# A landing ring of 8 slots that grows to 12, 18 and 26 in regions that fall free, in a hybrid attention and recurrence layer on 8 cores

## The chip, the cores and the metric

One Trainium2 chip; the program runs on all 8 of its cores at once, without any exchange between them. Each core computes 64 of the 512 tokens' outputs. The metric is the device time in microseconds of the slowest core, median over runs.

## What is computed

One decoder layer, float32, batch 1, 512 tokens, width 2048, and a final norm:

```
h = rmsnorm(x, norm_g)
q, k, v, f, z_attn, x_lru, z_lru = split(h @ w_in)           # w_in 2048 x 7176
attn = softmax(q k^T / sqrt(128) + cumsum of log forget gates, causal) v     # 8 heads of 128
attn = rmsnorm(attn, attn_norm_g) * silu(z_attn)
u = causal depthwise conv, width 4, of x_lru
lru = h_t = a_t h_(t-1) + sqrt(1 - a_t^2) (i_t u_t)          # a, i: block-diagonal gates
lru = rmsnorm(lru, lru_norm_g) * silu(z_lru)
out = rmsnorm(x + concat(attn, lru) @ w_out, final_norm_g)
```

## The kernel before

Every core reads all the weights (some 77.6 MB through one queue) and keeps none of them: the weights stream through a landing ring in SBUF. The stream is a list of units, `UNITS`, made by `stream()`. A unit is 128 partitions by 1024 float32 (512 KB), only an `xn` unit has 512 columns (256 KB). There are 155 units, numbered 0 to 154, in this order:

- x stage (0 to 32): `x`, `XA` and `Q` units, eight rounds.
- mix stage (33 to 57): `XB` and `ZL` units, the gates' weights `gA` and `gB`; the last `XB` unit is number 55.
- key stage (58 to 90): `KT, k` and `ZA, k - 1` by turns, and `ZA, 15` as number 90. In each round TensorE computes `keys(k)`, `scores(k - 2)` and one `own_step`.
- output, first part (91 to 104): `OL` 0 to 13, the recurrence's half of the output projection. It doesn't need the attention, so it stands beside the softmax. After OL 10 (`PROBS_AFTER = 11` steps) TensorE turns the probabilities (`turn_probs`), then come OL 11 to 13.
- value stage (105 to 136): `xn` 0 and 1 (105, 106), then `V, k` and `xn, k + 2` by turns (V 0 is 107, xn 2 is 108). TensorE computes `weigh(k)` from xn k and the probabilities, and `values(k)` from V k.
- output, second part (137 to 154): `OL` 14 and 15, then `OA` 0 to 15 (139 to 154).

**Who loads.** SyncE (`sp`) alone issues the units' DMAs, in the order of the list, at L333. Ahead of each it waits until the unit that lay in the same slot was used (`BEFORE[n]`: for units that are used as they land, `whole_used`, counted by TensorE; for units that are first split into a high and a low part, `lo_ready`, counted by VectorE). Since it is one engine with one queue, a wait holds back all that stands behind it. ScalarE issues a few other loads: `x_res` and `gain_out` (1 MB together) after OL 2, at L802 and L804.

**The ring before.** `RAW = 8` slots, unit n in slot n modulo 8. From unit 96 on (`LATE_FROM`) the ring has `RAW + RAW_LATE` = 14 slots: six more lie in `raw_late`, over the recurrence's tiles, and are open once `h_picked` reached 8, which is when VectorE picked the last of the recurrence's results (`pick_h`).

**Who uses.** `own_step`, `keys`, `values` and `out_step` on TensorE read a unit straight from its slot. `x`, `XA`, `XB`, gate and `xn` units are split: ScalarE writes the high part (`split_hi`), VectorE the low part (`lo_part`), into `xT_hi`/`xT_lo`, `gate_hl` or the ring `w_hl` of four (the ring's tile is `w_hl_ring`). ScalarE, VectorE and GpSimd each walk the same list of units, with `after(kind, i)` four units behind (`AHEAD = 4`). So ScalarE's `pT_hi` (the high part of the turned probabilities, hooked to OL 10) stands behind its split of xn 0, and the sigmoid of the attention's gate (`zs_A`, hooked to OL 13) stands behind its split of xn 2. TensorE's `weigh(0)` waits for `pT_split`, the first `values` for `zA_ready`, which VectorE gives after `zs_A`.

**Memory.** `xT_hi` and `xT_lo` (64 KB a partition together) hold x until the last scores. `after_scores` puts tiles of the value stage over them. `w_hl` takes 32 KB a partition; xn units use only 512 of its 1024 columns.

Of the kernel before, what the change touches and what calls it, by code (L numbers as in the profile page):

```python
# [22 lines left out]
F32 = mybir.dt.float32  # L23
F32R = mybir.dt.float32r
ALU = mybir.AluOpType
ACT = mybir.ActivationFunctionType
AX_X = mybir.AxisListType.X

P = 128
CORES = 8  # L30
S = 512
# [24 lines left out]

UNIT = 1024
RAW = 8
RAW_LATE = 6
SPLIT = 4  # L60
AHEAD = 4
OL_EARLY = 14
# [15 lines left out]
def stream():  # L78

    units = []  # L80
    for s in range(8):
        units += [("x", s), ("XA", s)] + [("own", 0)] * (s == 0) + [("Q", 2 * s), ("Q", 2 * s + 1)]
    for s in range(8):
        units += [("XB", s)] + [("gA", 0)] * (s == 0) + [("ZL", 2 * s)] + [("ZL", 2 * s + 1)] * (s < 7)
    units += [("gB", 0)]
    for k in range(KC):
        units += [("KT", k), ("ZA", k - 1) if k else ("ZL", KC - 1)]
    units += [("ZA", KC - 1)] + [("OL", i) for i in range(OL_EARLY)] + [("xn", 0), ("xn", 1)]
    for k in range(KC):
        units += [("V", k)] + [("xn", k + 2)] * (k + 2 < KC)  # L90
    units += [("OL", i) for i in range(OL_EARLY, 16)] + [("OA", i) for i in range(16)]
    return units


UNITS = stream()
AT = {unit: n for n, unit in enumerate(UNITS)}
# [5 lines left out]
RING_AT = {n: r for r, n in enumerate(IN_RING)}  # L102
# [3 lines left out]

LATE_FROM = -(-AT["OL", 0] // RAW) * RAW
SLOT = [n % RAW if n < LATE_FROM else (n - LATE_FROM + RAW) % (RAW + RAW_LATE) for n in range(len(UNITS))]  # L110
LOADS = [SLOT[:n + 1].count(SLOT[n]) for n in range(len(UNITS))]
BEFORE = [max((m for m in range(n) if SLOT[m] == SLOT[n]), default=None) for n in range(len(UNITS))]


def cols_of(kind):
    return S if kind == "xn" else UNIT


def hybrid_layer(nc, args):
    with ExitStack() as ctx:  # L120
        here = [-(-nc.sbuf_base // 32) * 32]

        def region(nbytes):
            at = here[0]
            here[0] += -(-nbytes // 32) * 32
            assert here[0] <= nc.sbuf_usable_end, (here[0], nc.sbuf_usable_end)
            return at

        def sb(name, shape, at, dt=F32):
            return nc.alloc_sbuf_tensor_at(name, shape, dt, offset=at, align_bytes=4)  # L130

        def own(name, shape, dt=F32):
            return sb(name, shape, region(4 * int(np.prod(shape[1:]))), dt)

        def sem(name):
            return ctx.enter_context(nc.semaphore(name))
# [8 lines left out]
        def after_scores(name, shape, dt=F32):  # L145
            at = late[0]
            late[0] += 4 * int(np.prod(shape[1:]))
            assert late[0] <= at_x + 8 * KC * S
            return sb(name, shape, at, dt)
# [6 lines left out]
        gain_out = after_scores("gain_out", [P, 2, S])  # L156
        y = after_scores("y", [P, 2, S])
        junk = after_scores("junk", [P, S])

        raw_early = own("raw_ring", [P, RAW, UNIT])  # L160
        w_hl = own("w_hl_ring", [P, SPLIT, 2, UNIT], F32R)
        own_g = own("own_g", [P, KC, OWN])
        gate_hl = own("gate_hl", [P, 2, UNIT], F32R)

# [13 lines left out]
        u_hl = own("u_hl", [P, 2, S], F32R)  # L178
        raw_late = sb("raw_late", [P, RAW_LATE, UNIT], at_u)
        x_own = sb("x_own", [P, D], at_u)  # L180
# [53 lines left out]
        bank = ctx.enter_context(nc.psum_tensor("bank", [P, 8, S], F32))  # L234


        raw_loaded = [sem(f"raw_loaded{s}") for s in range(RAW + RAW_LATE)]
        params_loaded, wf_loaded, x_own_loaded = sem("params_loaded"), sem("wf_loaded"), sem("x_own_loaded")
        late_loaded, stored = sem("late_loaded"), sem("stored")
        zeroed, consts_made, masks_made = sem("zeroed"), sem("consts_made"), sem("masks_made")  # L240
# [23 lines left out]
        scores_done, scores_read, maxed, exp_done, probs_ready = (  # L264
            sem(s) for s in ("scores_done", "scores_read", "maxed", "exp_done", "probs_ready"))
# [14 lines left out]
        def lo_ready(n):  # L280

            return lo_ready_dve, LO_COUNT[n]

        def used(unit):

            n = AT[unit]
            return (whole_used, WHOLE_AT[n] + 1) if n in WHOLE_AT else (unit_used, RING_AT[n] + 1)

        def col(vec, n):
            return param[:, vec + n:vec + n + 1]  # L290

        def raw(n):
            s = SLOT[n]
            return raw_early[:, s, :] if s < RAW else raw_late[:, s - RAW, :]

        def unit_hi_lo(n):
            s = RING_AT[n] % SPLIT
            return w_hl[:, s, 0, :], w_hl[:, s, 1, :]

        def turned(b):  # L300

# [15 lines left out]
        @block.sync  # L317
        def _(sp):
            for n, (kind, i) in enumerate(UNITS):
                if BEFORE[n] in WHOLE_AT:  # L320
                    sp.wait_ge(whole_used, WHOLE_AT[BEFORE[n]] + 1)
                elif BEFORE[n] == AT["own", 0]:
                    sp.wait_ge(own_gained, 1)
                elif BEFORE[n] is not None:

                    sp.wait_ge(*lo_ready(BEFORE[n]))
                    if UNITS[BEFORE[n]][0] == "x":

                        sp.wait_ge(sq_made, 2 * UNITS[BEFORE[n]][1] + 2)
                elif SLOT[n] >= RAW:  # L330

                    sp.wait_ge(h_picked, 2 * GROUP)
                sp.dma_start(raw(n)[:, 0:cols_of(kind)], args[kind][i]).then_inc(raw_loaded[SLOT[n]], 16)  # L333

            for half, ready in ((0, y_ready_act), (1, y_ready_dve)):
                sp.wait_ge(ready, 1)
                for g, rows in enumerate(ROWS):
                    at = (2 * half + g) * S
                    sp.dma_start(args["out"][:, at:at + S], y[rows, half, :]).then_inc(stored, 16)
            sp.wait_ge(stored, 4 * 16)  # L340
# [3 lines left out]
        def _(pe):  # L344
# [25 lines left out]
            def own_step(kind, k, b):  # L370

                n = AT[kind, k]
                pe.wait_ge(raw_loaded[SLOT[n]], 16 * LOADS[n])
                for g, rows in enumerate(ROWS):
                    mm = nc.tensor.matmul(bank[rows, b, :], own_g[:, k, :], raw(n)[:, g * S:(g + 1) * S],  # L375
                                          start=k == 0, stop=k == KC - 1)
                mm.then_inc(whole_used, 1)
# [242 lines left out]
        def _(act):  # L620
            def activate(dst, src, f, **kw):
                return nc.scalar.activation(dst, src, f, **kw)  # L622

            def split_hi(n):
                kind, i = UNITS[n]
                if kind in WHOLE or kind == "own":
                    return
                act.wait_ge(raw_loaded[SLOT[n]], 16 * LOADS[n])
                src = raw(n)
                if kind == "x":  # L630
                    for kk in range(2):
                        ins = activate(xT_hi[:, 2 * i + kk, :], src[:, kk * S:(kk + 1) * S], ACT.Copy,
                                       scale=col(V_G, 2 * i + kk))
                elif kind in ("gA", "gB"):
                    if kind == "gB":

                        act.wait_ge(gates_done, 2 * GROUP)
                    ins = activate(gate_hl[:, 0, :], src, ACT.Copy)
                else:
                    r, cols = RING_AT[n], cols_of(kind)  # L640
                    if r >= SPLIT:
                        act.wait_ge(unit_used, r - SPLIT + 1)
                    ins = activate(w_hl[:, r % SPLIT, 0, 0:cols], src[:, 0:cols], ACT.Copy)
                ins.then_inc(hi_ready, 1)

            act.dma_start(param[:], args["param"]).then_inc(params_loaded, 16)
# [322 lines left out]
        def _(dve):  # L969
# [7 lines left out]
            def lo_part(n):  # L977
                kind, i = UNITS[n]
                dve.wait_ge(hi_ready, LO_COUNT[n])
                src = raw(n)  # L980
                if kind == "x":
                    for kk in range(2):
                        k = 2 * i + kk
                        ins = nc.vector.scalar_tensor_tensor(  # L984
                            out=xT_lo[:, k, :], in0=src[:, kk * S:(kk + 1) * S], scalar=col(V_G, k),
                            in1=xT_hi[:, k, :].bitcast(F32), op0=ALU.mult, op1=ALU.subtract)
                elif kind in ("gA", "gB"):
                    ins = nc.vector.tensor_tensor(gate_hl[:, 1, :], src, gate_hl[:, 0, :].bitcast(F32), ALU.subtract)
                else:
                    r, cols = RING_AT[n], cols_of(kind)  # L990
                    ins = nc.vector.tensor_tensor(w_hl[:, r % SPLIT, 1, 0:cols], src[:, 0:cols],  # L991
                                                  w_hl[:, r % SPLIT, 0, 0:cols].bitcast(F32), ALU.subtract)
                ins.then_inc(lo_ready_dve, 1)

            def rows3(tile):
# [287 lines left out]
            for n in range(len(UNITS) + AHEAD):  # L1283
                if n < len(UNITS):
                    early(n)
                first = n >= AHEAD and UNITS[n - AHEAD][0] == "KT"
# [76 lines left out]
```

## Time and profile before

| | us |
|---|---|
| median of 3 runs (range) | 342.63 (341.42 to 367.38) |
| the profiled execution, device time | 341.55 |
| its span on the slowest core (core 1), first to last instruction | 339.8 |
| what lies around the span | 1.75 |
| spans of cores 0, 2, 4, 6 | 334.6, 335.0, 335.1, 335.1 |
| spans of cores 1, 3, 5, 7 | 339.8, 337.7, 338.8, 337.4 |

Of the 339.8 us TensorE is busy for 308.1 (91%), VectorE 162.1, ScalarE 123.7, GpSimd 112.0. The core's DMA engines moved 80.1 MB, 236 GB/s on average. The profile shows the slowest core unless another is named; "granted clock" is the share of TensorE's full clock. A busy TensorE is not one at its peak.

### The profile page before, as it was taken

Reading aid. Unit: us, or ns where it says so; the run is one execution under the profiler, and the core shown is the slowest. Engines: PE = TensorE matmul, PEld = TensorE weight load, DVE = VectorE, ACT = ScalarE, POOL = GpSimd, SP = SyncE. Lnnn points to the kernel's source line nnn. Section 1 sums busy time; section 2 is a strip of 40 time slices with the busy share of each in tenths; the row PEclk is TensorE's granted clock in tenths of the full one; section 3 lists DMA queues with packets and bytes.
Section 4 is the critical chain, followed back from the end, with each engine's and each line's share of the span. In section 5 each row is a group of like instructions: output and inputs, shape, how many; then the busy total and the mean of one; then the engine's idle time right before and its main releaser. Section 6 shows DMA issues by size and latency. Waiting matters only on the chain.

```text
span 339.8 us, 4419 instructions; the slowest of 8 cores (334.6 to 339.8 us)
## 1 busy us (share of the span) xinstructions
PE 308.1 (91%) x1758; PEld 212.7 (63%) x1758; DVE 162.1 (48%) x198; ACT 123.7 (36%) x189; POOL 112.0 (33%) x93
## 2 busy tenths in 40 slices
PE   0499999999999999999999999999972899999990
PEld 0366666663677666657678787777420888888330
DVE  1785786749827125955772133396721432220202
ACT  3324422225244289123443354511312653342101
POOL 6485676700502477950225223491000000000010
PEclk9999999999999999999999999999996799999997
DMA  6999999999256676876965577876999998899942
GB/s 168 318 328 289 281 299 264 269 291 246 68 170 178 185 185 149 222 189 201 279 214 177 183 192 210 224 218 179 283 298 316 341 304 266 241 296 324 330 192 62
DMA packets 23396, 80.10 MB, mean 236 GB/s; under 512 B 2768, under 2 KB 2896, under 8 KB 23248
## 3 DMA queue, kind: packets, MB, share of 16 engines
q1 hardware_dynamic: 22640, 77.60, 76.7%
q10 hardware_dynamic: 736, 2.22, 2.3%
q8 instruction: 14, 0.23, 0.3%
q14 instruction: 6, 0.05, 0.1%
HBM read 79.29 MB, written 0.52 MB: 235 GB/s over the span
## 4 chain that ended last, share of the span: by engine, by line
PE 85%; DMA 8%; DVE 5%; ACT 1%; issue 1%; ACTq 0%
PE bank L346 15%; PE bank L347 13%; PE bank L375 13%; PE bank L348 13%; PE bank L473 8%; DMA raw_ring<-in_xn 6%; PE bank L579 5%; PE bank L568 5%; PE bank L491 3%; PE bank L494 3%; PE bank L493 3%; DMA param<-in_param 2%; PE bank L413 1%; DVE u L1050 1%; PE bank L414 1%; PE bank L382 1%
## 5 line engine op out<-in xcount | busy, mean ns | idle before, releaser
L346 PE MATMUL bank<-xT_hi,w_hl_ring 128*128 128x512 f32 x128 | 52.4, 409 | 13.6 <-DVE w_hl_ring L991 13.4
L991 DVE TENSOR_TENSOR w_hl_ring<-raw_ring,w_hl_ring 128x1024 fp32r<-128x1024 f32 (+1 forms) x26 | 34.6, 1334 | 46.8 <-ACT w_hl_ring L622 46.7
L347 PE MATMUL bank<-xT_lo,w_hl_ring 128*128 128x512 f32 x128 | 51.0, 399 | 0.0
L348 PE MATMUL bank<-xT_hi,w_hl_ring 128*128 128x512 f32 x128 | 50.7, 396 | 0.0
L375 PE MATMUL bank<-raw_ring,own_g 128*64 128x512 f32 x192 | 48.5, 609 | 0.0
L346 PEld LDWEIGHTS bank<-xT_hi,w_hl_ring 128*128 128x128 f32 x128 | 24.7, 193 | 27.6 <-DVE w_hl_ring L991 17.7
L900 POOL TENSOR_TENSOR u_hl<-u,u_hl 128x512 fp32r<-128x512 f32 x8 | 14.3, 1790 | 70.5 <-ACT u_hl L622 70.5
L473 PEld LDWEIGHTS bank<-q_all,raw_ring 128*128 128x128 f32 x256 | 30.1, 191 | 9.3 <-issue 8.9
L962 POOL TENSOR_TENSOR y<-y,gain_out 128x512 f32<-128x512 f32 x1 | 1.3, 1272 | 95.9 <-ACT junk L622 95.9
L622 ACT ACTIVATE w_hl_ring<-raw_ring 128x1024 fp32r<-128x1024 f32 (+1 forms) x26 | 23.1, 888 | 23.8 <-DMA raw_ring<-in_xn 14.0
L473 PE MATMUL bank<-q_all,raw_ring 128*128 128x64 f32 x256 | 31.4, 276 | 0.0
L984 DVE SCALAR_TENSOR_TENSOR xT_lo<-raw_ring,param,xT_hi 128x512 fp32r<-128x512 f32 x16 | 22.9, 1472 | 16.4 <-ACT xT_hi L622 16.4
L1126 DVE TENSOR_TENSOR qk_lo<-bank,qk_hi 128x512 fp32r<-128x512 f32 x16 | 11.0, 688 | 39.2 <-ACT qk_hi L622 39.2
L348 PEld LDWEIGHTS bank<-xT_hi,w_hl_ring 128*128 128x128 f32 x128 | 24.6, 192 | 5.5
L347 PEld LDWEIGHTS bank<-xT_lo,w_hl_ring 128*128 128x128 f32 x128 | 24.6, 192 | 4.8
L622 ACT ACTIVATE qk_hi<-bank 128x512 fp32r<-128x512 f32 x16 | 9.6, 598 | 40.9 <-PE bank L494 37.0
L346 PE MATMUL bank<-pT_hi,w_hl_ring 128*128 128x512 f32 (+1 forms) x64 | 22.0, 344 | 2.6 <-DVE pT_lo L1265 2.6
L622 ACT ACTIVATE xT_hi<-raw_ring,param 128x512 fp32r<-128x512 f32 x16 | 10.7, 717 | 36.3 <-DMA raw_ring<-in_x 32.4
L894 POOL TENSOR_TENSOR sq<-raw_ring 128x512 f32<-128x512 f32 x15 | 17.5, 1164 | 19.0 <-DMA raw_ring<-in_x 17.8
L896 POOL TENSOR_TENSOR sq_sum<-sq_sum,sq 128x512 f32<-128x512 f32 x15 | 21.7, 1444 | 1.2
L348 PE MATMUL bank<-pT_hi,w_hl_ring 128*128 128x512 f32 (+1 forms) x64 | 21.3, 333 | 0.0
L347 PE MATMUL bank<-pT_lo,w_hl_ring 128*128 128x512 f32 (+1 forms) x64 | 21.3, 332 | 0.0
(171 smaller groups left out, 520.2 us busy)
## 6 DMA issues: line engine op xcount, KB each, us to landing
raw_ring<-in_Q SPq DMA_DIRECT2D x16, 512.0 KB, 6.5
raw_ring<-in_ZL SPq DMA_DIRECT2D x16, 512.0 KB, 7.0
raw_ring<-in_KT SPq DMA_DIRECT2D x16, 512.0 KB, 4.7
raw_ring<-in_ZA SPq DMA_DIRECT2D x16, 512.0 KB, 4.4
raw_ring<-in_V SPq DMA_DIRECT2D x10, 512.0 KB, 7.3
raw_ring<-in_OL SPq DMA_DIRECT2D x9, 512.0 KB, 5.4
raw_ring<-in_x SPq DMA_DIRECT2D x8, 512.0 KB, 7.8
raw_ring<-in_XA SPq DMA_DIRECT2D x8, 512.0 KB, 8.6
```

The costliest lines, as they stand in the source:

```text
L346: nc.tensor.matmul(dst, a_hi, b_hi, start=start, stop=False)
L347: nc.tensor.matmul(dst, a_hi, b_lo, start=False, stop=False)
L348: return nc.tensor.matmul(dst, a_lo, b_hi, start=False, stop=stop)
L375: mm = nc.tensor.matmul(bank[rows, b, :], own_g[:, k, :], raw(n)[:, g * S:(g + 1) * S], start=k == 0, stop=k == KC - 1)
L473: mm = nc.tensor.matmul(dst[:, :, h, :], w[:, h * P:(h + 1) * P], q, start=True, stop=True)
L568: mm = nc.tensor.matmul(bank[rows, 2, b * P:(b + 1) * P], G[:, k % 2, h, :], raw(n)[:, h * P:(h + 1) * P], start=k == 0 and b == 0, stop=k ...
L579: mm = nc.tensor.matmul(bank[rows, OUT_BANK[kind][half], :], (mixL if kind == "OL" else mixA)[:, k, :], raw(n)[:, g * S:(g + 1) * S], star ...
L622: return nc.scalar.activation(dst, src, f, **kw)
L894: nc.gpsimd.tensor_tensor(sq[:], src, src, ALU.mult).then_inc(sq_made, 1)
L896: nc.gpsimd.tensor_tensor(sq_sum[:], sq_sum[:], sq[:], ALU.add).then_inc(sq_added, 1)
L984: ins = nc.vector.scalar_tensor_tensor(out=xT_lo[:, k, :], in0=src[:, kk * S:(kk + 1) * S], scalar=col(V_G, k), in1=xT_hi[:, k, :].bitcast ...
L991: ins = nc.vector.tensor_tensor(w_hl[:, r % SPLIT, 1, 0:cols], src[:, 0:cols], w_hl[:, r % SPLIT, 0, 0:cols].bitcast(F32), ALU.subtract)
```

## The change

The ring grows three times. It keeps its 8 slots, and adds

- four (`raw_mid`) in the half of the `w_hl` region that xn units leave empty, once `XB, 7` was used (`used(("XB", 7))`). The xn units are split into a ring of their own, `xn_hl`, of 512 columns, in the first half of the same region;
- six (`raw_late`, as before) once `h_picked` reached 8;
- eight (`raw_last`) over xT, once the last scores are done (`scores_done`).

`place()` deals the slots out. Always the slot that was loaded longest ago is taken, where new slots count as the oldest from the unit at which they open. By that, units 64 to 67 open the four, units 68 to 99 take the slot of the unit 12 before, units 100 to 105 (OL 9 to 13 and xn 0) open the six, units 106 to 108 (xn 1, V 0, xn 2) take the slots of KT 15, ZA 14 and ZA 15, units 109 to 116 open the last eight, and from 117 on a unit takes the slot of the unit 26 before. What is computed, the order of the units, TensorE's order of work and the bytes moved stay the same.

```diff
--- before.py
+++ after.py
@@ -56,7 +56,9 @@
 
 UNIT = 1024
 RAW = 8
+RAW_MID = 4
 RAW_LATE = 6
+RAW_LAST = 8
 SPLIT = 4
 AHEAD = 4
 OL_EARLY = 14
@@ -106,8 +108,30 @@
 
 
 
-LATE_FROM = -(-AT["OL", 0] // RAW) * RAW
-SLOT = [n % RAW if n < LATE_FROM else (n - LATE_FROM + RAW) % (RAW + RAW_LATE) for n in range(len(UNITS))]
+AT_MID = RAW
+AT_LATE = AT_MID + RAW_MID
+AT_LAST = AT_LATE + RAW_LATE
+SLOTS = AT_LAST + RAW_LAST
+
+
+def place():
+
+    opens = [(AT["XB", 7] + RAW + 1, AT_MID), (AT["ZA", 13] + AT_LATE + 1, AT_LATE),
+             (AT["ZA", 15] + AT_LAST + 1, AT_LAST)]
+    sizes = {AT_MID: RAW_MID, AT_LATE: RAW_LATE, AT_LAST: RAW_LAST}
+    loaded = {slot: slot - SLOTS for slot in range(RAW)}
+    slots = []
+    for n in range(len(UNITS)):
+        for first, at in opens:
+            if n == first:
+                loaded.update({slot: slot - SLOTS for slot in range(at, at + sizes[at])})
+        slot = min(loaded, key=lambda one: loaded[one])
+        loaded[slot] = n
+        slots.append(slot)
+    return slots
+
+
+SLOT = place()
 LOADS = [SLOT[:n + 1].count(SLOT[n]) for n in range(len(UNITS))]
 BEFORE = [max((m for m in range(n) if SLOT[m] == SLOT[n]), default=None) for n in range(len(UNITS))]
 
@@ -156,9 +180,13 @@
         gain_out = after_scores("gain_out", [P, 2, S])
         y = after_scores("y", [P, 2, S])
         junk = after_scores("junk", [P, S])
+        raw_last = after_scores("raw_last", [P, RAW_LAST, UNIT])
 
         raw_early = own("raw_ring", [P, RAW, UNIT])
-        w_hl = own("w_hl_ring", [P, SPLIT, 2, UNIT], F32R)
+        at_w = region(8 * SPLIT * UNIT)
+        w_hl = sb("w_hl_ring", [P, SPLIT, 2, UNIT], at_w, F32R)
+        xn_hl = sb("xn_hl_ring", [P, SPLIT, 2, S], at_w, F32R)
+        raw_mid = sb("raw_mid", [P, RAW_MID, UNIT], at_w + 8 * SPLIT * S)
         own_g = own("own_g", [P, KC, OWN])
         gate_hl = own("gate_hl", [P, 2, UNIT], F32R)
 
@@ -234,7 +262,7 @@
         bank = ctx.enter_context(nc.psum_tensor("bank", [P, 8, S], F32))
 
 
-        raw_loaded = [sem(f"raw_loaded{s}") for s in range(RAW + RAW_LATE)]
+        raw_loaded = [sem(f"raw_loaded{s}") for s in range(SLOTS)]
         params_loaded, wf_loaded, x_own_loaded = sem("params_loaded"), sem("wf_loaded"), sem("x_own_loaded")
         late_loaded, stored = sem("late_loaded"), sem("stored")
         zeroed, consts_made, masks_made = sem("zeroed"), sem("consts_made"), sem("masks_made")
@@ -291,11 +319,16 @@
 
         def raw(n):
             s = SLOT[n]
-            return raw_early[:, s, :] if s < RAW else raw_late[:, s - RAW, :]
+            if s < AT_MID:
+                return raw_early[:, s, :]
+            if s < AT_LATE:
+                return raw_mid[:, s - AT_MID, :]
+            return raw_late[:, s - AT_LATE, :] if s < AT_LAST else raw_last[:, s - AT_LAST, :]
 
         def unit_hi_lo(n):
             s = RING_AT[n] % SPLIT
-            return w_hl[:, s, 0, :], w_hl[:, s, 1, :]
+            ring = xn_hl if UNITS[n][0] == "xn" else w_hl
+            return ring[:, s, 0, :], ring[:, s, 1, :]
 
         def turned(b):
 
@@ -327,9 +360,15 @@
                     if UNITS[BEFORE[n]][0] == "x":
 
                         sp.wait_ge(sq_made, 2 * UNITS[BEFORE[n]][1] + 2)
-                elif SLOT[n] >= RAW:
+                elif AT_MID <= SLOT[n] < AT_LATE:
+
+                    sp.wait_ge(*used(("XB", 7)))
+                elif AT_LATE <= SLOT[n] < AT_LAST:
 
                     sp.wait_ge(h_picked, 2 * GROUP)
+                elif SLOT[n] >= AT_LAST:
+
+                    sp.wait_ge(scores_done, 1)
                 sp.dma_start(raw(n)[:, 0:cols_of(kind)], args[kind][i]).then_inc(raw_loaded[SLOT[n]], 16)
 
             for half, ready in ((0, y_ready_act), (1, y_ready_dve)):
@@ -640,7 +679,7 @@
                     r, cols = RING_AT[n], cols_of(kind)
                     if r >= SPLIT:
                         act.wait_ge(unit_used, r - SPLIT + 1)
-                    ins = activate(w_hl[:, r % SPLIT, 0, 0:cols], src[:, 0:cols], ACT.Copy)
+                    ins = activate(unit_hi_lo(n)[0][:, 0:cols], src[:, 0:cols], ACT.Copy)
                 ins.then_inc(hi_ready, 1)
 
             act.dma_start(param[:], args["param"]).then_inc(params_loaded, 16)
@@ -987,9 +1026,10 @@
                 elif kind in ("gA", "gB"):
                     ins = nc.vector.tensor_tensor(gate_hl[:, 1, :], src, gate_hl[:, 0, :].bitcast(F32), ALU.subtract)
                 else:
-                    r, cols = RING_AT[n], cols_of(kind)
-                    ins = nc.vector.tensor_tensor(w_hl[:, r % SPLIT, 1, 0:cols], src[:, 0:cols],
-                                                  w_hl[:, r % SPLIT, 0, 0:cols].bitcast(F32), ALU.subtract)
+                    cols = cols_of(kind)
+                    hi, lo = unit_hi_lo(n)
+                    ins = nc.vector.tensor_tensor(lo[:, 0:cols], src[:, 0:cols], hi[:, 0:cols].bitcast(F32),
+                                                  ALU.subtract)
                 ins.then_inc(lo_ready_dve, 1)
 
             def rows3(tile):
```

## Rows read from the trace of the kernel before

**Rows 1.** The page's part 2, GB/s in 40 slices of 8.5 us.
```profile
GB/s 168 318 328 289 281 299 264 269 291 246 68 170 178 185 185 149 222 189 201 279 214 177 183 192 210 224 218 179 283 298 316 341 304 266 241 296 324 330 192 62
```
**Rows 2.** TensorE's waits, core 1, whole span: total us, times, longest.
```profile
PE bank L346 <- DVE w_hl_ring L991: 13.4, 1, 13.4
PE bank L579 <- DMA raw_ring<-in_OL: 6.5, 2, 5.2
```
**Rows 3.** Timeline of TensorE, core 1: start us, us, work [idle before].
```profile
240.11 4.51 PE L579 MATMUL bank<-raw_ring,mixL 128*64 128x512 f32 x20
244.46 5.32 PE L579 MATMUL bank<-raw_late,mixL 128*64 128x512 f32 x24
249.71 1.31 PE L539 MATMUL bank<-ident,probs 128*128 128x128 f32 x10
250.96 1.08 PE L579 MATMUL bank<-raw_ring,mixL 128*64 128x512 f32 x4
253.39 1.08 PE L579 MATMUL bank<-raw_ring,mixL 128*64 128x512 f32 x4 [1.36 <-DMA raw_ring<-in_OL]
259.64 1.97 PE L579 MATMUL bank<-raw_ring,mixL 128*64 128x512 f32 x4 [5.17 <-DMA raw_ring<-in_OL]
264.23 0.77 PE L346 MATMUL bank<-pT_hi,w_hl_ring 128*128 128x512 f32 x1 [2.62 <-DVE pT_lo L1265]
...
267.73 0.45 PE L346 MATMUL bank<-pT_hi,w_hl_ring 128*128 128x512 f32 x1
...
269.75 0.44 PE L568 MATMUL bank<-raw_ring,G 128*64 128x128 f32 x4
```
**Rows 4.** The chain that ended last, core 1: start us, us, what.
```profile
241.23 19.95 DMA raw_ring<-in_xn
```
**Rows 5.** Stretches, core 1 (busy of five engines, clock, DMA share, GB/s).
```profile
149.00:233.00 84.00, 83.63 (x534) 64.71 (x534) 42.77 (x51) 32.37 (x50) 29.74 (x21) 1.00 0.73 210
233.00:265.00 32.00, 22.85 (x136) 10.70 (x133) 13.07 (x32) 9.10 (x21) 0.00 (x0) 0.88 0.92 284
265.00:320.00 55.00, 55.00 (x473) 46.02 (x474) 12.98 (x21) 22.03 (x37) 0.00 (x0) 0.98 0.93 296
```
**Rows 6.** The same stretches from 233 us on, core 0.
```profile
233.00:265.00 32.00, 27.05 (x174) 16.11 (x173) 15.85 (x35) 13.62 (x27) 0.00 (x0) 0.93 0.99 321
265.00:320.00 55.00, 55.00 (x457) 42.95 (x458) 10.63 (x18) 16.69 (x29) 0.00 (x0) 0.98 0.93 307
```
**Rows 7.** Just after that stall, core 1 (TensorE, clock, DMA share, GB/s).
```profile
264.00:268.00 4.00, 3.77 (x13) 0.54 1.01 360
```
**Rows 8.** SyncE's timeline, core 1: start us, us spent issuing.
```profile
233.05 3.60 SPq L333 DMA_DIRECT2D raw_late<-in_OL  x6
...
248.10 8.20 SPq L333 DMA_DIRECT2D raw_late<-in_V  x1
```
**Rows 9.** Issued at 241 us, core 1: KB, median us to landing.
```profile
raw_ring<-in_xn SPq DMA_DIRECT2D x1, 256.0 KB, 19.9
```
**Rows 10.** The same issue, core 0.
```profile
raw_ring<-in_xn SPq DMA_DIRECT2D x2, 256.0 KB, 10.7
```
**Rows 11.** VectorE's timeline, core 1.
```profile
247.72 1.94 DVE L1256 SCALAR_TENSOR_TENSOR probs<-probs,row_inv,rstd_x 128x512 f32<-128x512 f32 x4
...
267.15 0.69 DVE L1110 TENSOR_TENSOR zs_A<-zs_A,param 128x512 f32<-128x512 f32 x1
```
**Rows 12.** ScalarE's timeline, core 1.
```profile
246.16 0.34 ACTq L802 DMA_DIRECT2D x_res<-in_x_res  x1
...
263.85 0.63 ACT L622 ACTIVATE w_hl_ring<-raw_ring 128x512 fp32r<-128x512 f32 x1 [0.25 <-DMA raw_ring<-in_xn]
```
**Rows 13.** TensorE's waits on core 0 between 235 and 270 us.
```profile
PE bank L568 <- DVE zs_A L1110: 4.2, 1, 4.2
```
**Rows 14.** DMA queues, core 1, 248 to 256 us: packets, MB, share.
```profile
q10 hardware_dynamic: 249, 0.89, 40.5%
```
**Rows 15.** Timeline of TensorE, core 1, last output steps.
```profile
328.91 2.74 PE L579 MATMUL bank<-raw_late,mixA 128*64 128x512 f32 x12
```

## The prediction

> **What bounds the kernel now.** I read the page's GB/s line first, then TensorE's waits, its timeline, the chain that ended last, and the transfers, always on the slowest core, 1, with core 0 beside it.
>
> The GB/s line shows a saw: about 300 in the x stage, near 200 through the mix and key stages (slices 11 to 27), about 300 and more from slice 28 on [rows 1]. TensorE's waits have two large entries: 13.4 us at the very start, which this change does not touch, and 6.5 us for `OL` units [rows 2]. The timeline shows where: the output steps run without a gap from 240.11 to 249.71, the probabilities are turned by 250.96, and then TensorE waits 1.36 us for OL 12, 5.17 us for OL 13, and 2.62 us for the low part of the turned probabilities, until `weigh(0)` begins at 264.23 [rows 3]. The chain puts the whole of it down to one transfer: xn 0, issued at 241.23 and landed 19.95 us later [rows 4]. It stood behind nine `OL` units that were issued from 233.05 on, when `h_picked` opened the six late slots. From 149 to 233 us the transfers ran at 210 GB/s, 0.73 of the DMA engines' time, with TensorE busy for 83.6 of 84 us [rows 5]. So in the key stage TensorE is the bound and transfers have room, and right behind it a burst is wanted that no slot could take earlier. Everywhere else after the start, TensorE is busy.
>
> **The change, part by part.**
>
> *The four slots at unit 64.* They let SyncE run 12 units ahead instead of 8 in the key stage. In each round two units are used and two loaded, so the lead is won once: four units, 2.1 MB. At 210 GB/s against the 284 to 296 of the later stretches [rows 5] there are 84 x 74 = 6.2 MB of room, three times that. TensorE gains nothing here (it has 0.4 us of idle time in 84). What changes is that OL 5 to 8 (units 96 to 99) take the slots of KT 13 to ZA 13 and are issued before 233 us.
>
> *The burst.* At 233.05 SyncE meets unit 100 and waits for `h_picked`, as it met unit 96 before [rows 8]. Counted from there, the bytes up to and with xn 0 were 9 `OL` units, 0.26 MB and the 1.05 MB of `x_res` and `gain_out`: 6.03 MB in 28.1 us, 214 GB/s as core 1's completions count. Now they are 5 `OL` units and xn 0, 2.88 MB: at 214 GB/s landed at 246.5, at 284 at 243.2. OL 9 is not wanted before 240.11 + 9 x 0.873 = 248.0 (0.873 is (249.71 - 240.11) / 11 steps [rows 3]). So no output step waits.
>
> *What is late next.* TensorE runs 11 steps to 249.71 and turns until 250.96, as before: the probabilities are ready at 247.72 + 1.94 = 249.66 [rows 11], just in time, so the softmax neither adds nor takes. Then three steps, 2.62 us: `weigh(0)` can begin at 253.57. ScalarE's and VectorE's parts of the turned probabilities trail the turning by under 2 us and are covered by those three steps. Saved: 264.23 - 253.57 = 10.66 us.
>
> *The clock.* In the stretch after the stall the granted clock is 0.54 [rows 7], between the levels of 1.2 and 2.4 GHz, and `weigh(0)` takes 3.50 us where `weigh(1)` takes 2.02 [rows 3]. TensorE had mostly idled for 13 us. Without the idle time this goes too: 1.48 us.
>
> *xn 2 and the gate.* `values(0)` is wanted at 253.57 + 2 x 2.02 = 257.61. It needs `zs_A`, which ScalarE makes behind its split of xn 2. From that split's begin to VectorE's end of `zs_A` it is 267.84 - 263.85 = 3.99 us [rows 11, 12]. So xn 2 must land by 253.6. It stands 3.93 MB after 233.05, 4.98 with all of ScalarE's two loads: at 284 GB/s it lands at 250.6, at 214 at 256.3. Core 0 waits 4.2 us at just this place today [rows 13]. Bounds 0 and 2.7 us late; I take 0, since V 0 and xn 2 are issued before 239 and ScalarE's loads at 246 can only delay their end.
>
> *The end.* From 233.05 to the last landing there are 39 units of 512 KB, 16 of 256 KB and 1.05 MB: 25.7 MB. Slots no longer limit it: OA 15 waits only for xn 12, which is used three rounds before the value stage ends. By core 1's own rates, 284 until 265 and 296 after [rows 5], it has all at 321.1; if the second stretch ran at the full share of its engines, 296 / 0.93 = 318, at 317.2. TensorE wants OA 15 at 328.91 + 2 x 0.87 = 330.65 before [rows 15], and 12.14 us earlier now: 318.5. So the last step is between 0 and 2.6 us late. I take 1.0, because core 0 finishes its share earlier at 307 to 321 GB/s [rows 6] and leaves core 1 more.
>
> The Trainium skill (HBM Reference, Specifications) says that with both cores of a pair streaming each gets about 358 GB/s; by that the 25.7 MB were in by 305 and the last term would be 0, 329.4 in the end. The stretches of this trace show 284 and 321 for the two, and I go by them.
>
> *Costs.* The waits are exchanged, not added, and stand on SyncE, which does nothing else. The new wait on `XB, 7` at unit 64 is met when TensorE begins the key stage, and unit 64 waited for ZL 14, which is used later. The split into `xn_hl` is the same instruction at another address. I cost both at 0; the four slots' lead hides them, and without it a late unit 64 has four landed units in front of it.
>
> *Sum.* 341.55 (span 339.8 and 1.75 around it) - 10.66 - 1.48 + 1.0 = 330.4. The median of the three runs is 1.1 above the profiled execution, and all that is said here is to be read with that much play.
>
> **Rivals.**
>
> 1. *Transfers set the last stage.* The saving at 264 is partly given back in the `OA` steps. If core 1 goes on at 284 GB/s to the end, 25.7 MB take 90.5 us, OA 15 lands at 323.5, 5.0 late: 334.4. For it speaks that all eight cores now stream without a break from 233 on; against it 296 with 0.93 share over 55 us [rows 5].
> 2. *ScalarE is held by a full queue.* SyncE was held 8.20 us by one issue at 248.10, with no slot missing [rows 8]; it had some eleven transfers outstanding (units 102 to 112, by the landing times). With more slots it gets there before ScalarE issues `x_res` at 246.16 [rows 12]. If ScalarE's issue is held as long, its parts begin at 254.4 and `weigh(0)`, 3.05 us behind them as from 261.18 to 264.23, at 257.4; with the slow clock again and the end's 1.0 covered: 330.4 + 3.8 + 1.5 - 1.0 = 334.7. Against it: its issues took 0.34 us while SyncE had nearly as much outstanding.
> 3. *Only the bytes count.* Completions on core 1 stay as slow as now (19.9 us against 10.7 on core 0 [rows 9, 10]), and the lead is worth 2.1 MB at 284, 7.4 us, with the slow clock kept: 334.2.
> 4. *It doesn't do what it says.* The key stage has no real room, units 96 to 99 land as late as now: 341.5. Against it the 0.73.
> 5. *Slower.* The landing rate itself falls when everything is queued, for ScalarE's loads took 40.5% of the engines in 8 us [rows 14] and core 1 completed at 214 GB/s over that burst. Below 25.7 MB / (330.65 - 233.05) = 263 GB/s the whole saving is gone, below 246 it is over 2% slower. At 214 all the way: OA 15 at 353.1, 364.0 in the end. Against it: today the same core brings 296 over 55 us.
>
> **How the numbers follow.** Forecast (327.5 to 332.5) 0.60, rival 1 0.13, rival 2 0.07, rival 3 0.07, rival 4 0.05, rival 5 0.04, something between 336 and 340 0.04. The measurement of this kernel tells about 2% from no change, 6.9 us: faster is all below 335.7, the first four cases but for their edges, 0.86; within 2% rival 4, the between and those edges, 0.10; slower 0.04. The range goes from 327.5 (no term late and the slower cores with less spread) to 336.0, which takes in rivals 1 to 3 and leaves some 0.15 out.
>
> **What would show it.** Right: no wait of TensorE for `OL` units; `weigh(0)` near 253.6 with the first matmul under 0.5 us; granted clock 1.0 between 250 and 268; cores 0 and 1 within 2 us of each other at the end; DMA share near 1 from 233 to about 315 and nothing after 320. Wrong: TensorE waiting in the `OA` steps (rival 1, 5); an issue of ScalarE at L802 longer than 1 us (2); a wait at `weigh(0)` or the first `values` (2, 3, or xn 2 late); GB/s unchanged between 150 and 233 (4). The forecast as a whole is wrong if OA 15 is over 3 us late or any stall over 3 us is left before it.

## The result and the profile after

| | before | after |
|---|---|---|
| median (range), us | 342.63 (341.42 to 343.88), 3 runs | 331.26 (330.52 to 332.6), 4 runs |
| after : before, 95% interval | | 0.9672 [0.9614, 0.973] |
| profiled execution, its span, us | 341.55, 339.8 (core 1) | 332.6, 330.9 (core 2) |
| spans of all cores, us | 334.6 to 339.8 | 327.1 to 330.9 |

Runs in which one die had a lower clock than the other are left out everywhere: here one of before's four, of 367.38 us, and so many in the later experiments that one to three runs of a kernel are quoted there, without an interval unless one is given, and of c2_late_xres only the cores of its undisturbed die.

The page's clock, DMA and GB/s lines of after, slices of 8.3 us, counted from 0. Against [rows 1] three slices of the key stage, 20 to 22 (165 to 190 us), carry clearly more: 301, 353 and 241 where they carried 214, 177 and 183. The lead is won there, once. From slice 30 to 37 the rate is level above 300.

```profile
PEclk9999999999999999999999999999999999999997
DMA  5999898898646455776999657767699999999952
GB/s 157 308 338 295 265 324 205 265 299 235 182 109 192 147 169 148 198 209 200 272 301 353 241 146 212 215 208 225 175 263 304 318 323 334 316 337 317 326 188 63
```

TensorE's waits on core 2, the slowest (line; what ended the wait: total us, times, longest), against [rows 2]. The start is still there; the waits for `OL` units are gone, and so is the one for `pT_lo`.

```profile
PE bank L385 <- DVE w_hl_ring L1031: 15.2, 2, 13.8
PE bank L655 <- ACT junk L661: 1.6, 1, 1.6
PE bank L385 <- issue: 0.8, 1, 0.8
PE bank L385 <- ACT r_gate L661: 0.4, 1, 0.4
PE bank L618 <- DMA raw_late<-in_OA: 0.3, 2, 0.2
```

TensorE's timeline on core 2 (start, us, work), against [rows 3]: eleven output steps, the turning, three steps, `weigh(0)`, `weigh(1)`, `values(0)`, and no idle time between them.

```profile
242.14 1.08 PE L618 MATMUL bank<-raw_mid,mixL 128*64 128x512 f32 x4
243.05 7.04 PE L618 MATMUL bank<-raw_ring,mixL 128*64 128x512 f32 x32
249.92 1.89 PE L618 MATMUL bank<-raw_late,mixL 128*64 128x512 f32 x8
251.74 1.31 PE L578 MATMUL bank<-ident,probs 128*128 128x128 f32 x10
252.98 2.79 PE L618 MATMUL bank<-raw_late,mixL 128*64 128x512 f32 x12
255.70 0.50 PE L385 MATMUL bank<-pT_hi,xn_hl_ring 128*128 128x512 f32 x1
...
257.68 0.45 PE L385 MATMUL bank<-pT_hi,xn_hl_ring 128*128 128x512 f32 x1
...
259.69 1.09 PE L607 MATMUL bank<-raw_mid,G 128*64 128x128 f32 x16
```

From OL 0 to `weigh(0)` it is 255.70 - 242.14 = 13.56 us, where core 1 before took 24.12. `weigh(0)` takes 1.98 us, where it took 3.50.

Stretches of core 2 (busy of five engines, clock, DMA share, GB/s), against [rows 5].

```profile
149.00:233.00 84.00, 83.63 (x530) 64.69 (x530) 40.74 (x49) 32.52 (x50) 31.76 (x22) 1.00 0.79 236
233.00:265.00 32.00, 32.00 (x220) 20.06 (x219) 18.14 (x38) 15.39 (x29) 0.00 (x0) 1.00 0.90 269
265.00:320.00 55.00, 54.92 (x446) 39.98 (x444) 10.80 (x17) 16.98 (x30) 1.27 (x1) 1.00 0.98 319
```

Between 149 and 233 us it moved (236 - 210) x 84 = 2.2 MB more: the four units of 2.1 MB, while TensorE was as busy as before. After 265 the DMA engines of this core are full and TensorE is too; the other seven moved 285 to 315 GB/s there, at a share of 0.87 to 0.95.

The end on core 2, against [rows 15]:

```profile
319.09 1.08 PE L618 MATMUL bank<-raw_late,mixA 128*64 128x512 f32 x4
320.32 1.08 PE L618 MATMUL bank<-raw_late,mixA 128*64 128x512 f32 x4 [0.15 <-DMA raw_late<-in_OA]
321.57 1.08 PE L618 MATMUL bank<-raw_late,mixA 128*64 128x512 f32 x4 [0.17 <-DMA raw_late<-in_OA]
```

The last steps stand 1.23 and 1.25 us apart instead of 0.87: 0.7 us late together.

TensorE's timeline of every core adds one thing. Before, `weigh(0)` began at 253.7 to 255.0 us on cores 0, 2, 4 and 6 and at 261.6 to 264.2 on 1, 3, 5 and 7. After, all eight lie between 253.0 and 255.7. The even cores had their stall later: core 0 waited 4.2 us at the first `values` [rows 13], and that step then took 1.98 us instead of 1.09. From OL 0 to the end it was 96.6 to 99.7 us on the odd cores before and 95.0 to 95.6 on the even ones; after it is 87.6 to 88.8 on all eight. So the change takes over 7 us from the cores that were less late, too.

### The profile page after: what moved, and what is told of

Its sections match the earlier page's. It is cut to its first block, busy times and chain, and to the rows that moved or that the text cites. A ratio compares the mean times of both kernels' runs of the same rounds, so it can differ in the third digit from the quotient of the medians.

```text
span 330.9 us, 4419 instructions; the slowest of 8 cores (327.1 to 330.9 us)
## 1 busy us (share of the span) xinstructions
PE 306.2 (93%) x1758; PEld 211.3 (64%) x1758; DVE 161.4 (49%) x198; ACT 123.7 (37%) x189; POOL 113.7 (34%) x93
## 4 chain that ended last, share of the span: by engine, by line
PE 80%; DMA 10%; DVE 6%; SPq 1%; ACT 1%; issue 1%; ACTq 0%
PE bank L385 14%; PE bank L414 12%; PE bank L386 12%; PE bank L387 12%; PE bank L512 8%; DMA raw_late<-in_OA 5%; PE bank L607 4%; PE bank L618 4%; PE bank L530 3%; PE bank L533 3%; PE bank L532 3%; DMA raw_ring<-in_x 3%; DMA param<-in_param 2%; DVE xT_lo L1023 1%; PE bank L452 1%; DVE u L1090 1%
## 5 line engine op out<-in xcount | busy, mean ns | idle before, releaser
L414 PE MATMUL bank<-raw_ring,own_g 128*64 128x512 f32 x168 | 42.0, 608 | 0.0
L1031 DVE TENSOR_TENSOR w_hl_ring<-raw_ring,w_hl_ring 128x1024 fp32r<-128x1024 f32 x16 | 27.2, 1701 | 17.8 <-ACT w_hl_ring L661 17.7
L661 ACT ACTIVATE xT_hi<-raw_ring,param 128x512 fp32r<-128x512 f32 x16 | 10.7, 715 | 38.4 <-DMA raw_ring<-in_x 34.1
L933 POOL TENSOR_TENSOR sq<-raw_ring 128x512 f32<-128x512 f32 x15 | 18.3, 1217 | 19.1 <-DMA raw_ring<-in_x 17.8
L512 PEld LDWEIGHTS bank<-q_all,raw_ring 128*128 128x128 f32 x176 | 20.7, 192 | 5.9 <-issue 5.7
L935 POOL TENSOR_TENSOR sq_sum<-sq_sum,sq 128x512 f32<-128x512 f32 x15 | 22.5, 1501 | 1.2
L512 PE MATMUL bank<-q_all,raw_ring 128*128 128x64 f32 x176 | 21.6, 276 | 0.0
L385 PE MATMUL bank<-pT_hi,xn_hl_ring 128*128 128x512 f32 (+1 forms) x64 | 21.4, 334 | 0.0
L530 PE MATMUL bank<-xT_hi,qk_hi 128*128 128x512 f32 (+1 forms) x64 | 21.1, 329 | 0.0
L387 PE MATMUL bank<-pT_hi,xn_hl_ring 128*128 128x512 f32 (+1 forms) x64 | 20.7, 323 | 0.0
L386 PE MATMUL bank<-pT_lo,xn_hl_ring 128*128 128x512 f32 (+1 forms) x64 | 20.6, 321 | 0.0
```

Of the source, the lines that this page charges most:

```text
L385: nc.tensor.matmul(dst, a_hi, b_hi, start=start, stop=False)
L386: nc.tensor.matmul(dst, a_hi, b_lo, start=False, stop=False)
L387: return nc.tensor.matmul(dst, a_lo, b_hi, start=False, stop=stop)
L512: mm = nc.tensor.matmul(dst[:, :, h, :], w[:, h * P:(h + 1) * P], q, start=True, stop=True)
L530: nc.tensor.matmul(dst, q1, xT_hi[:, k, 0:n], start=k == 0 and j > 0, stop=False, skip_group_check=True)
L933: nc.gpsimd.tensor_tensor(sq[:], src, src, ALU.mult).then_inc(sq_made, 1)
```

## The experiments

Three groups, each on one chip (labels with a, b and c). The first is timed against 13 runs of before (median 341.62, 340.28 to 343.72). The chip of the other two is quicker: before took 339.34 in the one, and 339.08, 339.1, 339.16, 339.47 and 340.76 in the other. So kernels of different groups are compared by ratio.

### Which of the new slots bring it

**a1_again**: the kernel after, once more. 

> The changed kernel as it is, as the yardstick of this group: 331 us, 329.5 to 332.5, whichever theory holds.

Measured: 331.59 (331.2 to 333.23), ratio 0.9698 [0.9648, 0.9748]. The result holds on another set of runs.

**a2_no_last**: without the last eight slots; 18 in all.

```diff
-RAW_LAST = 8
+RAW_LAST = 0
...
-        raw_last = after_scores("raw_last", [P, RAW_LAST, UNIT])
```

> Ring 8, 12, 18, without the eight slots over xT. Theory (the four early slots carry the whole gain, since only the burst behind 233 us was short of slots, and the transfers run in the same order): 331 us, within 1.0 of the changed kernel, no wait of TensorE for OL units. Rival (the deep ring is what lets the transfers run without a break to the end): waits in the OA steps or the value stage, 334 us or more.

Measured: 331.51 (331.04 to 331.96), ratio 0.9699 [0.9657, 0.9742]. Growing from 18 to 26 brings nothing that shows. That a unit which can be issued earlier, with the DMA engines full, only waits in the queue instead of in SyncE fits the share of 0.98, but is argued, not shown.

**a3_no_mid**: without the four slots at unit 64; the split of xn units into `xn_hl` and the last eight slots stay.

```diff
-RAW_MID = 4
+RAW_MID = 0
...
-    opens = [(AT["XB", 7] + RAW + 1, AT_MID), (AT["ZA", 13] + AT_LATE + 1, AT_LATE),
+    opens = [(AT["ZA", 13] + AT_LATE + 1, AT_LATE),
...
-        raw_mid = sb("raw_mid", [P, RAW_MID, UNIT], at_w + 8 * SPLIT * S)
```

> Ring 8, 14, 22: without the four slots in the key stage, with the last eight and with xn_hl. Theory: the nine OL units still start at h_picked, so 6.0 MB stand ahead of xn 0's landing: the stall of some 9 us is back, 340 to 343 us. Rival (depth of the ring behind 240 us counts as much as the early lead): 336 us or less. It also prices the split into xn_hl, which both expect at 0.

Measured: 340.94, ratio 0.9969 [0.9946, 0.9991]. TensorE's timeline on core 0, the slowest:

```profile
252.93 2.11 PE L617 MATMUL bank<-raw_ring,mixL 128*64 128x512 f32 x8
257.92 1.97 PE L617 MATMUL bank<-raw_ring,mixL 128*64 128x512 f32 x4 [2.88 <-DMA raw_ring<-in_OL]
262.99 0.77 PE L384 MATMUL bank<-pT_hi,xn_hl_ring 128*128 128x512 f32 x1 [3.10 <-DVE pT_lo L1304]
```

The stall and the slow first matmul (0.77 us) are back, so the gain is the four slots'. With a2 it follows that eight of the twelve new slots could be left out.

**a4_mid2**: two early slots instead of four (`RAW_MID = 2`).

> Two early slots instead of four: 1.05 MB less ahead of 233 us. Theory (a threshold: TensorE wants xn 0 at 250, each slot brings it 1.9 to 2.5 us earlier, four are more than needed): with core 1's completions at 214 GB/s xn 0 lands near 256 and weigh(0) starts near 259, 5 us late: 335 us, 333 to 337. Rival (only the bytes count, half the slots give half the gain, 5.6 us of 11.3): 337 us. Second rival (a burst at 284 GB/s is already in time with two): 331 us.

Measured: 337.4 (336.29 to 339.06), ratio 0.9876 [0.9822, 0.993]. The spans of cores 0 to 7 are 328.0, 335.8, 335.2, 328.6, 330.3, 336.4, 327.3 and 336.0: one core of each pair is as quick as in after, the other 6 to 9 us slower than its neighbour. TensorE's waits on a slow core, 5:

```profile
PE bank L607 <- DVE zs_A L1150: 5.5, 1, 5.5
```

and ScalarE's timeline there:

```profile
259.87 0.63 ACT L661 ACTIVATE xn_hl_ring<-raw_last 128x512 fp32r<-128x512 f32 x1 [6.68 <-DMA raw_last<-in_xn]
260.51 1.28 ACT L661 ACT_TABLE_LOAD   x1
261.81 0.60 ACT L661 ACTIVATE zs_A<-bank 128x512 f32<-128x512 f32 x1
```

`weigh(0)` is in time there (254.41 us). What is late is xn 2, which landed 19 us after its issue. The attention's gate stands behind its split, and the first `values` behind the gate. So with two slots the output steps and the softmax are covered, and the wait has moved one step on. The expectation had the stage wrong: it put the lateness at `weigh(0)`, near 259. Its range of 333 to 337 was missed by 0.4 us, and the rival that counts bytes alone, which said 337, is nearer; the time by itself doesn't tell the two apart.

### How much slack the end has, and what else was in the burst

**b1_extra4** and, repeated, **c1_extra4**: 18 slots as in a2_no_last, and four more loads of 512 KB from `in_OA` into a region over xT, behind V 4 to V 7. Nobody uses them; nothing of the computation changes.

```diff
+                if kind == "V" and 4 <= i < 8:
+                    if i == 4:
+                        sp.wait_ge(scores_done, 1)
+                    sp.dma_start(spare[:, i - 4, :], args["OA"][i]).then_inc(spare_loaded, 16)
```

> Ring 8, 12, 18 (which ran as fast as the changed kernel) and four further units of 512 KB, loaded behind V 4 to V 7 into the region that raw_last had, and used by nobody: 2.1 MB more in the transfers from 240 us on. It measures the slack of the step 'The end'. Theory (transfers and TensorE end together, to within 0 to 2.6 us): 2.1 MB at 0.31 MB per us are 6.8 us, less at most 2 us of slack: 336 to 338.5 us, with waits in the OA steps of the slowest cores. Rival (TensorE is the bound and the transfers have room): 331 to 332.5 us.

> The kernel of b1_extra4 again, whose timed runs were disturbed; its profiled execution took 337.1 us with 3.5 us of waits in the OA steps of core 0. Theory (no slack at the end): 336 to 338 us, 1.6% or more above the changed kernel. Rival (that execution was a chance): 332 us.

Measured: 335.63 and 337.06 in the one, 336.29 in the other, beside some 339.3 for before, a ratio of 0.99 where a2 has 0.970: about 7 us by that, 5 by the plain difference to a2. But neither after nor a2 was timed beside them on this chip, so the traces are the better witness. From OL 0 to the end it is 93.6 us on the slowest core of b1 and 93.0 on that of c1, where it is 88.8 on after's and 89.0 on a2's: 4 to 5 us. Core 0 of c1_extra4, 265 to 320 us, and its waits in the steps after:

```profile
265.00:320.00 55.00, 52.53 (x431) 38.48 (x429) 10.65 (x17) 16.68 (x29) 1.26 (x1) 1.00 0.99 330
```
```profile
PE bank L623 <- DMA raw_ring<-in_OA: 2.8, 7, 0.8
PE bank L623 <- DMA raw_late<-in_OA: 0.2, 1, 0.2
```

2.1 MB at the 330 GB/s shown are 6.4 us. The price is 4 to 5 us by the traces, so most of it reaches the end: the transfers of the kernel after have some 1.5 to 2.5 us of slack, and none if the ratio of 0.99 is taken at its word. TensorE waits for `OA` units now, in many small pieces and on all eight cores, and the DMA share is 0.99. From here on more bytes are more time, and fewer bytes alone would soon find TensorE busy for 54.92 of 55 us.

**b2_late_xres** and **c2_late_xres**: the kernel before, with ScalarE's loads of `x_res` and `gain_out` moved from OL 2 to V 1, and the addition that uses them from V 2 to V 10.

```diff
-                if (kind, i) == ("OL", 2):
+                if (kind, i) == ("V", 1):
...
-                if (kind, i) == ("V", 2):
+                if (kind, i) == ("V", 10):
                     dve.wait_ge(late_loaded, 3 * 16)
```

> The kernel before, with ScalarE's loads of x_res and gain_out (1.05 MB) moved from OL 2 to V 1, and VectorE's add_recurrent(0), which needs them, from V 2 to V 10. Theory (the stall is bytes in front of xn 0; these loads share the DMA engines with it): 4.98 MB instead of 6.03 stand ahead of xn 0, 3.7 us at 284 GB/s, 4.9 at 214: 337 to 338.5 us. Rival (only the order and the start of the unit loads set the landing): 341 to 342.

> The kernel of b2_late_xres again, for the same reason; its profiled execution took 334.4 us, below what I had worked out from bytes. Theory A (1.05 MB fewer bytes ahead of xn 0, 3.7 to 4.9 us): 337 to 338. Theory B, new (ScalarE's loads take more than their bytes: while they run, SyncE's units get 60% of the engines, and a unit is in only when its slowest engine is, so xn 0 lands 6 to 8 us earlier without them, and the clock stays up): 333.5 to 335.5 us.

Measured: 334.38 and 333.8 us against 339.34 for before, ratio about 0.985. Of c2 the spans of cores 0 to 3 are 329.1, 332.4, 332.4 and 328.1, where b2 has 328.6, 332.6, 332.6 and 328.5. Without one new slot, this is half of the change's gain (5 of 10 us).

The forecast of 337 to 338.5 was reckoned from the first chip's 342. From this chip's 339.34 the same 3.7 to 4.9 us make 334.4 to 335.6, and what was measured, 5.0 and 5.5 us less, lies at the lower edge of that or just below it. The surplus that theory B of c2 was made for is mostly the quicker chip. TensorE's timeline on core 1 of b2_late_xres:

```profile
253.70 1.08 PE L579 MATMUL bank<-raw_ring,mixL 128*64 128x512 f32 x4 [1.22 <-DMA raw_ring<-in_OL]
254.96 1.08 PE L579 MATMUL bank<-raw_ring,mixL 128*64 128x512 f32 x4 [0.18 <-DMA raw_ring<-in_OL]
258.56 0.47 PE L346 MATMUL bank<-pT_hi,w_hl_ring 128*128 128x512 f32 x1 [2.52 <-DVE pT_lo L1265]
```

From OL 0 (240.27) to `weigh(0)` it is 18.3 us here, 24.1 on the same core before. But that core was the worst of before. Its four late cores took 20.8 to 24.1 us, 21.9 in the mean; those of b2 (1, 2, 5 and 7) took 15.4 to 18.3, 16.9 in the mean, and c2's cores 1 and 2 took 15.5 and 16.9. So 1.05 MB moved out of the burst took some 5 us off. The first matmul behind it takes 0.47 us instead of 0.77 on cores 1, 5 and 7, but 0.67 on core 2. By their bytes alone the loads were worth 3.7 (at 284 GB/s) to 4.9 (at 214). The queues between 246 and 254 us, packets, MB, share of 16 engines, on core 1 of before:

```profile
q1 hardware_dynamic: 578, 1.87, 71.8%
q10 hardware_dynamic: 165, 0.63, 27.8%
```

and of b2_late_xres:

```profile
q1 hardware_dynamic: 844, 2.59, 100.3%
```

The units' queue moved 0.72 MB more in these 8 us, about what ScalarE's had taken (0.63). The xn units issued at 240 to 243 us landed after 14.0 us, and xn 0 of before after 19.9 [rows 9]. That the loads cost more than their bytes is not shown: of before there is no profile from this chip, and a4_mid2, which takes the same 1.05 MB out of the burst by two early slots, has a ratio of 0.9876 [0.9822, 0.993], where the moved loads have 0.984 to 0.985, and 0.9855 [0.981, 0.99] in c4_small_edits below. Byte for byte the two ways can't be told apart.

**b3_mid2_late_xres**: both halves, two early slots and the later loads.

> Two early slots (337.4 us) with the same move of the loads. Its slow cores waited 3.7 to 5.5 us at the first values, for the gate behind xn 2, which lands while ScalarE's loads run. Theory (bytes in front of xn 2): the move takes 3.7 us off its landing, the wait falls under 2 us and the slow clock behind it goes: 332 to 334 us. Rival (two slots are short in any case): 336 us or more.

Measured: 332.95 and 331.38, ratio 0.977 to 0.981, between a4_mid2 (0.988) and after (0.970). No core waits at the first `values` any more; core 2 keeps 1.2 us at `pT_lo`. So moving ScalarE's loads does for a core that stalls what the third and fourth slot did: it brings xn 2 in time.

### An attempt to go further

**b4_masks** and **c3_masks**: the kernel after, with VectorE's four operations for `own_key`, `cap` and `own_mask` moved from ahead of the first unit to units 7, 11, 12 and 15, since TensorE's first wait is now the only large one.

> The changed kernel with VectorE's four operations on the masks (own_key, cap twice, own_mask) moved from ahead of the first unit to units 7, 11, 12 and 15. They stand 7.58 to 11.12 in the trace, ahead of xT_lo, which otherwise could begin behind xT_hi at 8.9. Theory (TensorE's first wait of some 14 us ends with VectorE, and all that follows is TensorE-bound): VectorE's first parts begin about 1.5 to 2 us earlier, 329.5 us. Rival (the x stage is bound by transfers behind it, so an early begin is waited away): 331 to 331.5 us.

> The kernel of b4_masks again; its profiled execution took 329.4 us. Theory (an earlier begin stays to the end): 329.5 us, 0.5 to 2 below the changed kernel's 331.4, ratio to the kernel before near 0.964. Rival (waited away in the x stage, where transfers run at the full share): 331.4, ratio near 0.970.

Measured: 329.43 in the one, 330.4 and 332.58 in the other. Beside that chip's 339.3 that is 0.971 to 0.98: no gain over after is shown. The first matmul begins at 11.13 us on core 0 instead of 11.95 and at 12.49 on core 2 instead of 13.81. But VectorE's first two low parts of x take twice as long, here on core 0 of b4_masks and then on core 0 of after:

```profile
6.97 2.87 DVE L1023 SCALAR_TENSOR_TENSOR xT_lo<-raw_ring,param,xT_hi 128x512 fp32r<-128x512 f32 x2 [6.97 <-ACT xT_hi L661]
```
```profile
9.26 1.40 DVE L1023 SCALAR_TENSOR_TENSOR xT_lo<-raw_ring,param,xT_hi 128x512 fp32r<-128x512 f32 x2
```

and the clock stays low longer: on core 0 the matmuls of 0.63 us last until 16.4 us, and until 14.2 in after. So on that core part of what is won at the start is given back within 6 us. In b4's profiled execution the rest stays: OL 0 begins at 238.75 to 240.09 us (239.5 to 242.1 in after), and all cores end at 326.8 to 327.7. The two runs of c3 were 1.0 and 3.2 us slower, so whether an earlier begin lasts stays open.

**c4_small_edits**: before's ring with both edits of b2 and b4.

> The kernel before, ring of 8 and 14, with both small edits: ScalarE's loads moved to V 1 and the masks moved behind the first units. If theory B and the earlier begin both hold they add: 334.4 - 1.5 = 333 us, 332 to 334. If the ring's lead does what nothing else does: 336 or more.

Measured: 335.12 and 334.07, ratio 0.9855 [0.981, 0.99], as b2_late_xres alone: the 333 that both edits were to give together was not reached, and no gain of the earlier begin shows. On cores 1 to 3 TensorE still waits 2.2 to 2.6 us for `pT_lo`. After's ratio of 0.970 stands 0.016, 5 us, below it: so much the early slots bring that these two edits do not.

No version measured here beats the kernel after by a difference that shows; a2_no_last equals it with 32 KB a partition less.

## Why the prediction was right

The forecast was 330.4 us (327.5 to 336.0), faster by over 2% with 0.86. The medians are 331.26 and 331.59, the profiled execution 332.6. The mechanism held: four slots that open while TensorE is the bound bring the burst forward, and the stall goes with its slow clock. Two steps of the sum were off all the same, the landing of xn 0 and the entry of the slowest core, and neither changed the outcome much.

- *Room in the key stage*: right. 2.2 MB more passed between 149 and 233 us at no cost to TensorE.
- *The burst and what is late next*: right in what no longer waits, off in the landing. The forecast for OL 0 to `weigh(0)` was 13.46 us, measured 13.56. But xn 0 and xn 1, issued at 238.27 and 238.75 us, landed 10.7 and 11.5 us later, near 249 and 250, outside the 243.2 to 246.5 that was reckoned for xn 0. On this core SyncE came to unit 100 at 235.07 us instead of 233.05; from there it is 13.9 us for 2.88 MB, 207 GB/s, a little below the slower of the two rates. Between 233 and 265 us the DMA share was 0.90, not near 1 as expected. It did no harm, since `weigh(0)` wanted xn 0 only at 255.70.
- *The clock*: right, 1.98 us for `weigh(0)`; 250 to 268 us is at the full clock:

```profile
250.00:268.00 18.00, 18.00 (x133) 1.00 0.98 316
```

- *xn 2 and the gate*, taken as 0 of 0 to 2.7: right in the kernel after, where `values(0)` follows without a wait and the gate is ready 1.5 us ahead of it on all eight cores. That this holds at the lower bound owes something to chance: core 3 of a2_no_last, with the same four slots, waited 0.37 us there. And a4_mid2 shows it as the next to bind: with half the slots four cores wait there, 3.6 to 5.5 us.
- *The end*, taken as 1.0 of 0 to 2.6: 0.7 us, and b1 and c1 show why a term was due at all. The rate after 265 us was 319 GB/s at a share of 0.98, the upper of the two rates that bounded it, and not the 296 of before. The Trainium skill (HBM Reference, Specifications) gives each core about 358 GB/s with both of a pair streaming; between 265 and 320 us no core of any run here moved more than 334 (core 1 of b2_late_xres), and that with its engines busy all the time, so the measurement decides.
- *Costs at 0* (the wait on `XB, 7`, the split into `xn_hl`, the last eight slots): right by a2 and a3, though a3 has these and is 0.3% quicker than before, not slower.
- *The slowest core*: missed. The sum started from core 1's entry into the output part at 240.11 us. In the profiled execution after, core 2 came there at 242.14 (the first wait is 13.8 us instead of 13.4, and a second of 1.4 follows it); cores 0 to 7 lie between 239.5 and 242.1, before between 239.4 and 241.0. These 2.03 us are nearly the whole of 332.6 - 330.4 = 2.2. It is spread of the x stage, where the program is the same before and after; the range held it, the sum did not name it.

The rivals. *Transfers set the last stage*: not so by 5 us, but close: b1 and c1 are this rival made real. *ScalarE is held by a full queue*: no. Its issues on core 2 took as long as before, while SyncE was held 6.77 us by one issue, again at no cost:

```profile
248.19 0.33 ACTq L841 DMA_DIRECT2D x_res<-in_x_res  x1
248.56 0.76 ACTq L843 DMA_DIRECT2D gain_out<-in_gain_out  x1
```
```profile
254.05 6.77 SPq L372 DMA_DIRECT2D raw_ring<-in_V  x1
```

*Only the bytes count* and *it doesn't do what it says*: no. *Slower*: no, 319 GB/s against the 246 that it needed. What no step of the prediction held is that ScalarE's loads alone, moved away, bring half of the gain; counting them by their 1.05 MB, as it did, gives nearly that.

## What to carry to other kernels

Look for a stage in which TensorE is busy and the DMA engines are not, right ahead of one that stalls: slots that open there turn idle transfer time into lead, and their worth is the stall with the slow clock behind it. Count the slots that the next late item needs (here output steps, then xn 0, then xn 2 and the gate); four did all of it, two left the last item late, and eight more brought nothing. Before buying slots, look who else loads in the burst: moving 1 MB of another queue out of it brought half of the gain, about what the same 1 MB brought by two early slots. How much slack is left afterwards is measured by adding loads that nobody uses. And compare a new run with the old kernel on the same chip: 2.3 us between two chips looked like a mechanism here.

## What the hardware showed that was not expected

- In a burst the two cores of a pair are not served alike. Between 233 and 265 us of before, cores 0, 2, 4 and 6 moved 314 to 321 GB/s and 1, 3, 5 and 7 moved 267 to 284, and the odd cores reached `weigh(0)` 7 to 10 us after the even ones. With two early slots one core of every pair ended at 327.3 to 330.3 us and the other at 335.2 to 336.4, and the slow ones were 1, 2, 5 and 7. Which one it is follows the order in which they arrive: in 43 of the 44 pairs of eleven profiles (all but those of c2, c3 and c4), the core that began OL 0 later (by 0.1 to 2.7 us, each counted from its own start) moved fewer GB/s in these 32 us. The exception is a pair only 0.17 us apart, cores 2 and 3 of a1_again. So half a microsecond of spread from the x stage grew to 10 us at `weigh(0)` on cores 0 and 1 of before. That the order is the cause was not tried.
- The same 256 KB load landed 19.9 us after its issue on core 1 of before, 10.7 us on core 0 of the same execution, and 14.0 us on core 1 of b2_late_xres.
- Not every stall is paid for in clock too: after 5.45 us at the first `values` on core 5 of a4_mid2 the step took 1.97 us instead of 1.09, while after 1.22, 0.18 and 2.52 us on core 1 of b2_late_xres the next matmul took 0.47, as at the full clock; on its core 2, after 2.55 us, it took 0.67.
- VectorE's first two low parts of x took 1.40 us when begun at 9.26 us, on core 0 of after, and 2.87 when begun at 6.97, on core 0 of b4_masks. GpSimd was busy for 2.25 of the 2.87 us there and not at all in the 1.40 here; that it is the cause was not tried. The sixteen low parts of after take 1.47 us each in the mean, so the short ones are the exception.
